# A two-layer diffusion trunk: the third pass's transposes moved from TensorE to VectorE and a trip through DRAM

**Profiler page.** How to read it: one execution, slowest core, us unless ns; L and a number is a source line. 1 busy time by engine, 2 the same in 40 slices (tenths; PEclk the granted TensorE clock), 3 DMA queues, 4 the chain that set the end, 5 groups by cost and what they waited for, 6 DMA issues and landing times.

```text
span 1840.7 us, 34752 instructions; the slowest of 8 cores (1833.1 to 1840.7 us)
## 1 busy us (share of the span) xinstructions
PE 1780.1 (97%) x12659; PEld 924.5 (50%) x12659; DVE 925.9 (50%) x1494; ACT 1005.9 (55%) x1411; POOL 261.9 (14%) x439
## 2 busy tenths in 40 slices
PE   5899999999999999999999998999999999999997
PEld 1444545445555555555555554444444444444443
DVE  2455656523333333311111125777867777777776
ACT  1255554457777777777777765434424434344342
POOL 1111111100000200000000001313314213133140
PEclk9899999999999999999999999999999999999999
DMA  9959898332313982121010002113123031130211
GB/s 245 222 165 251 247 248 255 118 110 89 110 47 104 182 203 88 58 77 53 2 53 1 13 12 104 58 58 115 35 81 115 1 115 69 47 126 22 82 47 46
DMA packets 58811, 187.43 MB, mean 102 GB/s; under 512 B 8979, under 2 KB 17299, under 8 KB 53013
## 3 DMA queue, kind: packets, MB, share of 16 engines
q1 hardware_dynamic: 50454, 167.04, 28.1%
q0 software_dynamic: 6752, 18.04, 5.9%
q10 hardware_dynamic: 1440, 0.12, 0.1%
HBM read 153.62 MB, written 47.49 MB: 109 GB/s over the span
## 4 chain that ended last, share of the span: by engine, by line
PE 80%; DVE 6%; DMA 5%; issue 3%; POOL 3%; ACT 2%; SPq 0%; another core or an unknown queue 0%; DVEq 0%; POOLq 0%; ACTq 0%
PE ps L806 37%; PE ps L991 14%; PE ps L1005 14%; PE ps L988 8%; PE ps L894 2%; DMA rs_d<-sb_rstd 2%; DMA sb_ada_f<-w_ada0b 2%; POOL sb_rstd L1565 2%; ACT sb_junk L1105 2%; PE ps L967 1%; PE ps L1054 1%; PE ps L1075 1%; POOL sb_epsd L1563 1%; DVE sb_z L1551 1%; DVE sb_z L1479 1%
## 5 line engine op out<-in xcount | busy, mean ns | idle before, releaser
L1182 ACT ACTIVATE sb_PT<-ps 128x1024 bf16<-128x1024 f32 x552 | 536.2, 1021 | 155.9 <-PE ps L988 155.9
L991 PE MATMUL ps<-sb_q,sb_ckvT 128*128 128x512 bf16 x1088 | 326.5, 382 | 0.0
L1005 PEld LDWEIGHTS ps<-sb_ckv_aug,sb_PT 128*128 128x128 bf16 x4416 | 275.4, 98 | 73.7 <-issue 11.1
L1005 PE MATMUL ps<-sb_ckv_aug,sb_PT 128*128 128x129 bf16 x4416 | 304.0, 220 | 2.6 <-DVE sb_Oc L1406 0.9
L806 PE MATMUL ps<-sb_h1T,sb_W_inc 128*128 128x512 bf16 x1280 | 282.8, 379 | 0.0
L1563 POOL TENSOR_SCALAR sb_epsd<-sb_ms 128x1 f32<-128x1 f32 (+1 forms) x150 | 67.1, 447 | 1089.4 <-ACT sb_junk L1105 1086.6
L1406 DVE COPY sb_Oc<-ps 128x387 f32<-128x387 f32 (+1 forms) x60 | 27.2, 510 | 369.3 <-PE ps L1005 368.7
L806 PEld LDWEIGHTS ps<-sb_h1T,sb_W_inc 128*128 128x128 bf16 x1280 | 124.0, 98 | 143.9
L1105 ACT ACTIVATE sb_junk<-ps 128x1024 bf16<-128x1024 f32 (+2 forms) x160 | 106.9, 675 | 138.4 <-PE ps L806 98.2
L988 PE MATMUL ps<-sb_q,sb_kpeT 64*128 64x512 bf16 x1088 | 165.1, 381 | 0.0
L1214 ACT ACTIVATE sb_uu<-ps 128x512 f32<-128x512 f32 x80 | 47.8, 597 | 193.6 <-PE ps L806 191.3
(11 more groups left out here) (177 smaller groups left out, 1971.2 us busy)
## 6 DMA issues: line engine op xcount, KB each, us to landing
sb_ada_s<-w_ada SPq DMA_DIRECT2D x32, 512.0 KB, 5.5
sb_x<-xs SPq DMA_DIRECT2D x6, 2048.0 KB, 22.7
sb_xT<-xsT SPq DMA_DIRECT2D x6, 2048.0 KB, 15.0
sa_d<-sb_sa SPq DMA_DIRECT2D x8, 1024.0 KB, 23.1
sb_sa<-sa_d SPq DMA_DIRECT2D x8, 1024.0 KB, 8.7
sb_x3a<-xs SPq DMA_DIRECT2D x16, 512.0 KB, 6.5
sb_x3b<-xs SPq DMA_DIRECT2D x16, 512.0 KB, 6.0
ys<-sb_x3a SPq DMA_DIRECT2D x16, 512.0 KB, 2.8
```

Of the source, the lines that this page charges most:

```text
L991: ins = e.matmul(out, ckvT[:, j * 128:(j + 1) * 128], q_[:, h0 + h, p0:p0 + w], start=not rope_first, stop=rope_first)
L1005: ins = e.matmul(O_acc(n0 + n_), P_[:, c:c + 128], ckv_aug[:, j, 0:129], start=new and (n0 + n_) % 3 == 0, stop=(a["end"] or not a["sample ...
L1182: e.activation(out=PT[:, a["f"] % 4], in_=SL[a["sl"]][:], func=AF.Exp, scale=SM_SCALE).then_inc(free[a["sl"]])
```

**Starting point.**

- time, median of 3 runs: 1840.43 us (1839.9 to 1841.08)
- profiled execution, its own time: 1841.74 us
- its span, slowest core: 1840.7 us
- TensorE matmul busy: 1780.1 us (97%)
- ScalarE, VectorE, GpSimd busy: 1005.9 (55%), 925.9 (50%), 261.9 us (14%)
- chain that ended last, by engine: PE 80%, DVE 6%, DMA 5%
- one block of the third pass (1379.95 to 1453.56 us): 73.61 us: TensorE 72.96, VectorE 54.63, ScalarE 28.85, GpSimd 19.89 us busy; granted clock 1.00; 72 GB/s
- stretch 1386.87 to 1406.72 us in it: 19.85 us: TensorE 19.20, VectorE 16.84, ScalarE 11.58 us busy

**Reference program.**

```
x = x + gate * RMSNorm(mixer_l(RMSNorm(x) * (1 + scale) + shift))      # layers 0 and 1

layer 0: latent attention (low-rank keys, rotary part) and multi-scale pooling,
         each times SiLU(gate), concatenated, @ w_out_ap
layer 1: u, v, g = split(h @ w_in_c)
         u = gelu(u); v = layernorm(gelu(v))
         sv = w_s (128 x 128, on chunks of 128 positions) applied to v, + b_s
         out = (u * sv * silu(g)) @ w_out_c
```

**Modification.** From block 1 (the second block) on, the transposes of the normed rows leave TensorE. After each a3, VectorE transposes 32x32 blocks of 128 normed rows into `xt`; SyncE writes them to DRAM with four stores and, once these have landed, reads them back with one load into `h1r`, with channels on the partitions. ScalarE then scales and shifts them into `h1T` in eight pieces of 128x128 (stage chan); before, ScalarE and VectorE did four pieces of 128x512 each from PSUM. `xt` lies over `th`, and `h1r` over `m1`. Each v product now waits for its own 128 rows.

```diff
     def out3(s):
         stage("a3", {"a3": 1}, prs=s["rs"], t=s["t"], **block(s["b"]))
+        if s["b"]:
+            stage("turn", t=s["t"], **block(s["b"]))
+
+    def chan(b, t):
+        stage("chan", t=t, **block(b))
...
             v = [vals(b, 0)]
+            chan(b, 2)
             if back:
                 fin2(back)
             v.append(vals(b, 1))
             vnorm(v[0])
+            chan(b, 3)
             v.append(vals(b, 2))
...
             d2 = fin1(b, 2)
+            chan(nb, 0)
             fin2(d1, add=False)
-            trans3(nb)
             fin2(d2, add=False)
             fin3(d1)
+            chan(nb, 1)
             fin3(d2)
             back = fin1(b, 3)
...
+                elif k == "turn":                     # SyncE
+                    b, t = a["b"], a["t"]
+                    i = 4 * (b - 1) + t
+                    e.wait_ge(xt_ok, i + 1)
+                    for q in range(4):
+                        e.dma_start(out=h1_d[b, t].rearrange("(p j) (q n) -> q j p n", p=4, q=4)[q],
+                                    in_=xt[32 * q:32 * q + 32, t % 2].rearrange("j (p n) -> j p n", p=4)).then_inc(h1_out, 16)
+                    e.wait_ge(h1_out, 64 * (i + 1))
+                    e.wait_ge(g_ok, 8 * b)
+                    e.dma_start(out=h1r[:, t], in_=h1_d[b, t]).then_inc(h1_in, 16)
...
                 elif k == "v":                        # TensorE
...
+                    if a["b"]:
+                        e.wait_ge(h1_ok, 4 * (a["b"] - 1) + a["t"] + 1)
...
+                elif k == "chan":                     # ScalarE
+                    b, t = a["b"], a["t"]
+                    e.wait_ge(h1_in, 16 * (4 * (b - 1) + t + 1))
+                    for c in range(8):
+                        ins = e.activation(out=h1T[:, c, t * 128:(t + 1) * 128].rearrange("j (q i) -> j q i", q=4),
+                                           in_=h1r[:, t].rearrange("j (q c i) -> j q c i", q=4, i=32)[:, :, c], func=AF.Identity, scale=Gc[1][:, c, a["j"]:a["j"] + 1], bias=Sc[1][:, c, a["j"]:a["j"] + 1])
+                    ins.then_inc(h1_ok)
...
+                elif k == "turn":                     # VectorE
+                    b, t = a["b"], a["t"]
+                    i = 4 * (b - 1) + t
+                    e.wait_ge(x1n_ok, 4 * b + t + 1)
+                    if t == 0:
+                        e.wait_ge(m1_ok, 8 * b)
+                    if i >= 2:
+                        e.wait_ge(h1_out, 64 * (i - 1))
+                    e.transpose(out=xt[:, t % 2], in_=x1n[:, t, :].rearrange("k (m p i) -> k p m i", p=4, i=32)).then_inc(xt_ok)
```

More of the change, by code:

```diff
@@ L237, in fin3 @@
         stage("d3", {"d3": 1}, z2=s["z2"], t=s["t"], **block(s["b"]))
-    def trans3(b):
-        for p in range(2):
-            stage("trans3", {"h": 1}, slot=True, p=p, **block(b))
     def trans3t(t):
@@ L247, in vals @@
     def vals(b, t, t_sl=None):
-        stage("v", {"rs": 1, "v": 1}, slot=True, t=t, t_sl=t_sl or spots("trans3", 2), **block(b))
+        stage("v", {"rs": 1, "v": 1}, slot=True, t=t, t_sl=t_sl or (), **block(b))
         return plan[-1]
@@ L408, in build_program @@
     gp_d = nc.dram_tensor("gp_d", [2, 2, D], F32, kind="Internal").ap()
+    h1_d = nc.dram_tensor("h1_d", [N_BLOCKS, 4, 128, D], BF16, kind="Internal").ap()
     rs_d = nc.dram_tensor("rs_d", [N_BLOCKS, 512], F32, kind="Internal").ap()
@@ L567, in build_program @@
         th = at("th", [128, 2, 512], F32)
+        keep = where[0]
+        h1r = at("h1r", [128, 4, D], BF16)
+        where[0] = keep - 4096
+        xt = at("xt", [128, 2, D], BF16)
+        where[0] = keep
         m1 = at("m1", [128, 4, 512], F32)
@@ L615, in build_program @@
         y_out = [sem("y_out%d" % i) for i in range(2)]
+        xt_ok, h1_out, h1_in, h1_ok = sem("xt_ok"), sem("h1_out"), sem("h1_in"), sem("h1_ok")
         x1_ok, x1n_ok, vg_ok, bn_ok, vn_ok, th_ok, m1_ok, g_ok, y_ok = (
@@ L1049, in tensor_program @@
                                lambda kk: W_out[:, kk, i * 512:(i + 1) * 512], done if i else None)
[L1050 to L1056, removed]
                 elif k == "v":
@@ L1194, in scalar_program @@
                     ins.then_inc(free[a["sl"]])
[L1195 to L1200, removed]
+                elif k == "chan":
[5 more added lines that the diff above has]
+                    ins.then_inc(h1_ok)
                 elif k == "v":
@@ L1488, in vector_program @@
                                     op0=ALU.mult).then_inc(x1n_ok)
[L1489 to L1494, removed]
+                elif k == "turn":
[7 more added lines that the diff above has]
+                    e.transpose(out=xt[:, t % 2], in_=x1n[:, t, :].rearrange("k (m p i) -> k p m i", p=4, i=32)).then_inc(xt_ok)
                 elif k == "v":
```

**Outcome.** Slower: a run takes 2.7% more time than it did.

The changed kernel takes 1892.5 us (median of 4 runs, 1887.84 to 1894.81) where the kernel before, over 4 runs, takes 1840.76: a ratio of 1.0271, 95% interval 1.0256 to 1.0286, so 2.7% slower. The profiled execution took 1887.84 us, and its slowest core spanned 1886.8. Executions in which a die was disturbed are left out of all ratios and of the table of pairs further down; the medians given include them, which moves none by more than 1.1 us.

The account below looks back on a forecast made before the run. TensorE was taken to set the third pass's pace, busy 72.96 of 73.61 us a block. With 23 us saved against 21 to 39 us of new waits, it predicted 1847 us, 8 times in 10 between 1827 and 1862.

Parts of the forecast that it names:

- The direction: Whole kernel: slower was given a chance of 0.54, faster 0.32, within 0.2% 0.14.
- the chain of causes: Third pass: TensorE loses transposes and their wait, but waits for ScalarE's small pieces and the fourth rows' late trip.
- the sum of the new waits: Third pass: TensorE's new waits for turned rows come to 21 to 39 us, against 23 us saved.
- The transposes and the wait around them go: Third pass, ahead of products on new rows: 2.55 us go away in each of nine blocks, 23 us in all.
- ScalarE's eight pieces make the first rows 1.0 us late: Each block: first rows 1.0 us late, second fits, third about 0.9, fourth some 0.4 late; 2.3 us a block.
- these two terms: Third pass: 23 us saved without transposes, against 2.3 us a block of waiting for ScalarE; gain nearly gone.
- The fourth trip stands behind the load: SyncE's queue: the fourth rows' store waits behind the 1 MB mix load; fourth wait about 2 us longer where it happens.
- the start of the load back: Fourth rows' trip: the load back can start near 1413 and lands near 1416, where ScalarE wants it at 1414.
- the whole fourth wait: TensorE before the fourth rows: some 0.4 us late, and about 2 us longer in blocks where the trip is delayed.

**Why the prediction was wrong, point by point.**

The forecast was 1847 us (1827 to 1862), slower by a third of a per cent; it was 1892.5, slower by 2.7%. The direction and the chain of causes were right. What failed is the sum of the new waits: 21 to 39 us were allowed for it, and on the slowest core they cost 63, because one wait was mis-sized and none was given a price for the clock behind it.

**The main cause** is the trip through DRAM of each block's fourth 128 rows: its four small stores stood in SyncE's queue behind the 1 MB load of the mix, a later block's input. With that load issued behind the trip, and nothing else changed, the kernel took 1862 us in place of 1892: 30 of the 52 us. The Trainium skill, "DMA: Bandwidth & Descriptors", section "Queues, rings and completion order", says that SyncE's DMAs use one ring on each of the 16 DMA engines and that descriptors are consumed in ring order. The trace agrees: behind the load no packet of the four stores moved for 5.1 us in the block with the longest wait, and it was 7.5 to 8.4 us until the load back could be issued; with the load out of the way it was 3.5 to 4.3 us on the same core, and 6.3 in the one block where another load stood there.

- *The transposes and the wait around them go, 23 us in nine blocks.* Right: with the mix's load moved and ScalarE's eight pieces made one (which leaves out the modulation by channel), a block took 70.86 us on a core whose waits were gone, 2.5 less than the average of 73.33 before, 22 us in nine blocks.
- *ScalarE's eight pieces make the first rows 1.0 us late, the third 0.9, the fourth 0.4.* Right almost to the digit: 1.03, 0.99 and 0.37 us, in the blocks without the load. With one piece in their place the kernel got 25.7 us faster. So these two terms nearly cancel, as forecast: 73.72 us a block against 73.33, 3.5 us in nine.
- *The fourth trip stands behind the load and lands near 1416, 2 us later than ScalarE wants it.* The mechanism was right and the start of the load back too: forecast as 1413 in the old kernel's time, it came 37.4 us after the block's first product, which by the old block's first product at 1376.33 (1399.40 here) is 1413.7. What was mis-sized is the whole fourth wait, forecast at 2.4 us (at the upper end in all nine blocks, though the load is issued in seven) and measured at 28.1 us over those seven, 4.0 each. In the block with the longest wait the load back took 5.8 us to land (the longest of 36) where the forecast had 3, and ScalarE's pieces behind it 3.2, where the forecast had 2.9.
- *No term for the clock.* The step that failed outright: the price of a wait was taken as its length. Behind six of the seven long waits the granted clock was 0.58 to 0.73, and the sixteen products behind each took 4.9 to 6.2 us in place of 3.61: 11.5 us.
- *The sum on one core.* On core 1, the slowest of after, the third pass, counted from its first product on the normed rows, went from 731.0 us (1107.24 to 1838.2) to 771.6 (1115.23 to 1886.8), 40.6 us more. The terms add up to it: 47.0 of recorded idle time, 11.5 of lower clock, and about 4.3 that the records hide (0.16 at each of 27 waits: 64 products whose record is 13.98 us long start 13.81 us ahead of the next), 63 in all, less 22.3 saved. The slowest core also came to the third pass 5.6 us later than the slowest of before did (1115.23 to 1109.67). Together that is the 46 us between the two profiled executions; the changed kernel's was the fastest of its four.
- *What the forecast took for granted, that a change in the third pass leaves the first alone.* It doesn't look so. With the mix's load moved and nothing else, the kernel is still 20 us above the kernel before. In the profiled executions the slowest core (1861.7 to 1840.7 us) takes 12.2 us more in the third pass (743.2 to 731.0) and comes to it 8.8 us later (1118.48 to 1109.67). Of the 12.2 us, about 3.5 are what the small pieces cost above the transposes, and about 8.5 the waits that this core keeps, with the clock behind them; a core without long waits took 734.7. The late start is on one core of each pair: attention starts there at up to 401 us, against 392.6 at most before. The Trainium skill, "HBM Reference", section "Specifications (TRN2)", says that the two cores of a pair share the bandwidth of one stack; no run here shows whether that is why one of them lags. Adding 10 MB of unused DRAM to the kernel before cost 5 us, adding the trips' bytes as copies that nothing waits for 5 us, and without the added tensor the kernel with the load moved was no nearer to the kernel before (1.0109 of it, with the tensor 1.0094). So the cause of the late start, 5.6 us between the slowest cores for the changed kernel and 8.8 with the load moved, stays open.

**What to carry to other kernels.**

A round trip through DRAM on the path to the next product is priced by what its queue holds when it starts, not by its own size: look at which bulk load the same engine issues just ahead, and issue that one behind if its data is needed much later (here that gave back 30 us). Splitting work into more, smaller pieces on an engine with idle time still costs where that engine stands between a product and its operand: eight pieces took 3.2 us where one took 1.2. And a wait of TensorE is longer than its idle time if the clock falls behind it: read the granted clock of the products after the wait.

**What the runs showed of the hardware.**

TensorE's clock fell behind idle times of a few microseconds in an otherwise full pass: on the slowest core of the changed kernel, after seven waits of 2.29 to 6.06 us, sixteen products took up to 6.20 us, at a granted clock down to 0.58, while after its waits of about 1 us they took 3.61. It wasn't the length alone: on one core (core 5 of the changed kernel) a wait of 3.27 us was followed by a group at full clock and one of 2.35 us by sixteen products that took 5.30, at 0.68.

VectorE's 32x32 turn of 128x1024 bf16 took 1.25 us, no faster than its f32 passes of that size (1.23 us for an addition). The Trainium skill, "VectorE: DVE Perf Modes", section "The three transpose paths", says that it turns 32x32 blocks only, not a whole 128x128; the trip through DRAM, which puts the blocks in place, is what that cost here: 3.2 us from the first store to the load back where nothing stood ahead in the queue, and 2.5 us or more until that had landed.

A small DMA waits for a large one that the same engine issued ahead of it: the first of the 512-byte packets of four stores started about 5 us after their issue behind a 1 MB load, and 0.8 us after it where nothing had been issued just ahead, as the DMA packets of the changed kernel's slowest core show.

The two cores of a pair ended 11 to 17 us apart in five of the kernels run, and 4 to 8 us in the kernel before. A part of it is there when attention starts, although the first pass is the same in its instructions, and the core that lags changes from run to run.
